# MoBA's first two key blocks as a fifth pair of seven block products, with two of its sums made at the end of the first FFN

**Trace summary.** One profiled execution on the slowest core, in us unless ns is written; L12 is line 12 of the kernel. 1 busy time (PEld: TensorE's weight loads), 2 busy tenths in 40 slices (PEclk: granted clock), 3 DMA queues, 4 the chain that ended last, 5 costly groups with the idle time before them and its releaser, 6 DMA issues.

```text
span 937.1 us, 16357 instructions
## 1 busy us (share of the span) xinstructions
PE 929.0 (99%) x6546; PEld 868.2 (93%) x6546; DVE 820.2 (88%) x1854; ACT 279.2 (30%) x628; POOL 1.4 (0%) x8
## 2 busy tenths in 40 slices
PE   9999999999999999999999999999999999999997
PEld 8889999999999998889999999999898888898886
DVE  5779999999999988779999999998899985899963
ACT  1032122222222011263122221220424563624561
POOL 0000000000000000000000000000000000000000
PEclk9999999999999999999999999999999999999999
DMA  9952555464544750757254555546962428443101
GB/s 351 403 190 81 193 190 203 145 238 168 238 166 146 247 231 9 296 210 286 94 198 170 213 191 214 185 156 215 353 227 95 164 92 285 154 155 106 33 1 46
DMA packets 36573, 171.88 MB, mean 183 GB/s; under 512 B 5000, under 2 KB 8592, under 8 KB 23056
## 3 DMA queue, kind: packets, MB, share of 16 engines
q1 hardware_dynamic: 34976, 168.94, 49.1%
q10 hardware_dynamic: 1520, 1.89, 0.6%
HBM read 169.74 MB, written 2.64 MB: 184 GB/s over the span
## 4 chain that ended last, share of the span: by engine, by line
PE 99%; DMA 0%; DVE 0%; issue 0%; ACT 0%; DVEq 0%
PE bank L1353 29%; PE bank L1425 15%; PE bank L1073 10%; PE bank L1745 6%; PE bank L1511 5%; PE bank L1138 4%; PE bank L1731 3%; PE bank L1331 3%; PE bank L1145 3%; PE bank L1609 2%; PE bank L1628 2%; PE bank L1119 2%; PE bank L1551 1%; PE bank L1085 1%; PE bank L1677 1%; PE bank L1657 1%
## 5 line engine op out<-in xcount | busy, mean ns | idle before, releaser
L1425 PE MATMUL bank<-work,fring 128*128 128x128 f32 x1008 | 115.5, 275 | 0.0
L1425 PEld LDWEIGHTS bank<-work,fring 128*128 128x128 f32 x1008 | 114.0, 192 | 0.0
L2598 DVE SCALAR_TENSOR_TENSOR work<-work,cols 128x256 f32<-128x256 f32 x240 | 98.9, 479 | 1.0 <-ACT work L925 0.5
L1353 PE MATMUL bank<-sq,fring 128*128 128x128 f32 x640 | 84.2, 275 | 0.0
L745 ACT ACTIVATE work<-work,cols 128x256 f32<-128x256 f32 x88 | 48.0, 594 | 104.7 <-DVE work L2326 92.3
L1353 PE MATMUL bank<-ring,fring 128*128 128x128 f32 x640 | 78.0, 275 | 0.0
L1353 PE MATMUL bank<-sq,ring 128*128 128x128 f32 x640 | 78.0, 275 | 0.0
L1353 PEld LDWEIGHTS bank<-sq,fring 128*128 128x128 f32 x640 | 77.7, 192 | 0.0
L1353 PEld LDWEIGHTS bank<-ring,fring 128*128 128x128 f32 x640 | 74.7, 192 | 0.0
L1353 PEld LDWEIGHTS bank<-sq,ring 128*128 128x128 f32 x640 | 74.7, 192 | 0.0
L2339 DVE SCALAR_TENSOR_TENSOR work<-work,cols 128x256 f32<-128x256 f32 x176 | 71.5, 478 | 0.0
(11 more groups left out here) (433 smaller groups left out, 1748.0 us busy)
## 6 DMA issues: line engine op xcount, KB each, us to landing
ring<-in_ring SPq DMA_DIRECT2D x60, 1024.0 KB, 7.0
fring<-in_up SPq DMA_DIRECT2D x44, 1024.0 KB, 7.0
ada_w<-in_ada SPq DMA_DIRECT2D x48, 512.0 KB, 6.4
fring<-in_down SPq DMA_DIRECT2D x44, 512.0 KB, 4.8
ring<-in_ring SPq DMA_DIRECT2D x2, 800.0 KB, 5.7
ring<-in_first SPq DMA_DIRECT2D x3, 512.0 KB, 6.2
bias_skewed<-bias_rows SPq DMA_DIRECT2D x1, 1536.0 KB, 13.9
consts<-in_consts SPq DMA_DIRECT2D x1, 1185.5 KB, 10.0
```

Source lines behind the costliest of these rows:

```text
L1353: last = mm(bank[:, P * at:P * (at + 1)], w[:, k, P * c:P * (c + 1)], x[:, k, :], start=(k == 0), stop=(k == 3))
L1425: last = mm(bank[:, at + P * c:at + P * (c + 1)], w[:, P * c:P * (c + 1)], x, start=(i == 0 and at == 0 and c == 0), stop=(i == FF_STEPS - 1),
L2598: marks[c] = link(v.scalar_tensor_tensor(b_y[:, c, :], b_a[:, c, tap:tap + T], col("conv_w_2", 124 * l + 4 * tap + c), b_y[:, c, :], ALU.m ...
```

**Starting point.**

| | before |
|---|---|
| median of 3 runs | 939.52 us (938.94 to 939.89) |
| profiled execution, its own time | 938.87 us |
| its span | 937.1 us |
| TensorE (PE) busy | 929.0 us, 99% |
| VectorE (DVE) busy | 820.2 us, 88% |
| ScalarE (ACT) busy | 279.2 us, 30% |
| granted TensorE clock, mean | 0.999 |
| chain that ended last | PE 99% |

**Task.**

```python
h = h + conv_ffn(h, f_norm[0], f_w_up[0], f_conv_w[0], f_conv_b[0], f_w_down[0])
...
kv = rmsnorm(h, kv_norm) @ w_kv                    # 256x1024 by 1024x2048
k, v = split(kv, 2)
k = apply_partial_rope(rmsnorm(k by heads, k_norm), cos, sin)
q = apply_partial_rope(rmsnorm((rmsnorm(h, b_norm) @ w_q) by heads, q_norm), cos, sin) * 128 ** -0.5
o = softmax(causal(q @ k.T)) @ v                   # 8 heads of 128
h = h + o @ w_o
```

**Patch.** Blocks 16 and 17 become a fifth pair, in front of the other four, which move up by one. Its sums have a buffer of their own in `work`, and one x difference goes into `nwt`. Of its sums, VectorE makes the x difference during the second half of the FFN's last down products, and two sums of weights (`first_terms`) just ahead of the FFN's last `down_out`; the two other sums of weights follow after the other x differences. The order of the seven products of the new pair differs from that of the others. The sum of squares for the norm moves into the new pair, the turning of 1/rms into tokens into the second pair, and `residual_norm`, the weight sums of the second pair and Newton's step are put in a new order. The new pair's results are summed on VectorE before the x of the queries is made. Semaphore counts shift with it (hunks that only shift counts are left out).

```diff
@@ -173,16 +173,19 @@
         m_e = [W(8704, 9088), W(9088, 9472), lny[:, 0:384], nwt[:, 0:384]]
         m_pt = [W(9472 + 384 * i, 9856 + 384 * i) for i in range(2)]
         m_y = three(W(0, 2048), DC)
-        A_PAIRS = ((18, 19), (20, 21), (22, 23), (24, 25))
-        A_BANK = ((6, 2, 3, 4), (6, 5, 0, 1), (7, 2, 3, 4), (6, 7, 0, 1))
-        A_FIRST = ((0, T), (T, 2 * T), (0, T), (0, T))
+        A_PAIRS = ((16, 17), (18, 19), (20, 21), (22, 23), (24, 25))
+        A_BANK = ((3, 0, 1, 5), (6, 2, 3, 4), (6, 5, 0, 1), (7, 2, 3, 4), (6, 7, 0, 1))
+        A_FIRST = ((0, T), (0, T), (T, 2 * T), (0, T), (0, T))
         A_TURN_BANK = (5, 2, 3, 4)
         A_RAW = 10240
         a_all = fring[:, :, :, :].rearrange("p a b c -> p (a b c)")
-        a_s1, a_s2, a_sl = [[a_all[:, 3072 * i + 1024 * j:3072 * i + 1024 * j + 1024].rearrange("p (k n) -> p k n", k=4)
-                             for i in range(2)] for j in range(3)]
+        early_sums = [three(W(9096 + 1024 * j, 10120 + 1024 * j), 4) for j in range(3)]
+        a_s1, a_s2, a_sl = [[early_sums[j]] +
+                            [a_all[:, 3072 * i + 1024 * j:3072 * i + 1024 * j + 1024].rearrange("p (k n) -> p k n", k=4)
+                             for i in (0, 1, 0, 1)] for j in range(3)]
         a_t = [[a_all[:, 6144 + 2048 * i + 512 * j:6656 + 2048 * i + 512 * j].rearrange("p (k n) -> p k n", k=4)
                 for j in range(4)] for i in range(2)]
+        a_t[0][0] = three(nwt[:, :], 4)
         M_PAIRS = ((2, 3), (4, 5), (6, 7), (8, 9), (10, 11))
         K_BANK = ((2, 3), (4, 5))
         V_BANK = ((6, 4, 5, 3), (6, 2, 0, 7))
...
@@ -761,7 +764,7 @@
 
             squares(2)
             root(3, 3, 3, pb[7][:, 0:T], D)
-            banks = {0: 0, 1: 1, 10: 6, 11: 7}
+            banks = {10: 6, 11: 7}
 
             def rows_out(s):
 
...
@@ -794,23 +797,23 @@
 
                 act.wait_ge(S("m_raw"), 9 + i)
                 raw = a_all[:, A_RAW:A_RAW + 1024].rearrange("p (j b n) -> p j b n", j=2, b=TB)
-                dst, at = ((a_kt, 512), (a_qt, 0), (a_qt, 512), (a_v, 0))[i]
+                dst, at = ((a_kt, 0), (a_kt, 512), (a_qt, 0), (a_qt, 512), (a_v, 0))[i]
                 for b in range(TB):
                     nc.scalar.activation(three(dst[:, b, at:at + 512], 2), raw[:, :, b, :],
                                          ACT.Copy, scale=rcol[:, b:b + 1]).then_inc(S("tok_out"), 2)
 
+            pair_out(0)
             act.wait_ge(S("rcol_done"), 2)
-            rows_out(0)
-            rows_out(1)
-            pair_out(0)
             pair_scaled(0)
-            head_squares(0)
             pair_out(1)
             pair_scaled(1)
+            head_squares(0)
             pair_out(2)
             pair_scaled(2)
+            pair_out(3)
+            pair_scaled(3)
             head_squares(1)
-            pair_out(3)
+            pair_out(4)
             def turned_out(i, m):
 
                 act.wait_ge(S("a_turned"), 4 * i + m + 1)
...
@@ -1481,53 +1484,58 @@
                         mm(bank[:, P:T], v(1, n - 2), pt[:, T:DIAG], start=False, stop=True)\
                             .then_inc(S("o_done"), 1)
 
-            token(16, pb[0], xg, x_ready=xg_ready(16))
-            ss(3, pb[7][:, 0:T])
-            token(17, pb[1], xg)
-            pe.wait_ge(S("rstd_done"), 4)
-            token_rstd(pb[7])
-            def pair_of(i, waits, ready):
+            def pair_of(i, waits, order=(0, 1, 6, 2, 3, 4, 5)):
 
                 val, gate = [slot8(n) for n in A_PAIRS[i]]
-                x, t = (xg, a_t[0]) if i in (0, 3) else (a_xq, a_t[1])
+                x, t = (xg, a_t[0]) if i in (0, 1, 4) else (a_xq, a_t[1])
                 x11, x12, x21, x22 = x[:, 0:4, 0:P], x[:, 0:4, P:T], x[:, 4:8, 0:P], x[:, 4:8, P:T]
-                factors = ((val[:, 0:4], x11), (val[:, 4:8], x21), (a_s2[i % 2], t[1]), (a_s1[i % 2], t[0]),
-                           (gate[:, 0:4], t[2]), (a_sl[i % 2], x22), (gate[:, 4:8], t[3]))
+                factors = ((val[:, 0:4], x11), (val[:, 4:8], x21), (a_s2[i], t[1]), (a_s1[i], t[0]),
+                           (gate[:, 0:4], t[2]), (a_sl[i], x22), (gate[:, 4:8], t[3]))
                 first, second, third, fourth = [pb[n] for n in A_BANK[i]]
                 lo, hi = A_FIRST[i]
                 places = (first[:, lo:hi], second[:, 0:T], second[:, T:2 * T], third[:, 0:T], third[:, T:2 * T],
                           fourth[:, 0:T], fourth[:, T:2 * T])
-                for n in (0, 1, 6, 2, 3, 4, 5):
+                for n in order:
                     if n in (0, 6):
                         arrived(pe, A_PAIRS[i][n // 6])
                     if n == 1:
                         waits()
-                    if n == 6:
-                        pe.wait_ge(S("t_ready"), 6 if i in (0, 3) else 7)
+                    if i == 0 and n == 3:
+                        pe.wait_ge(S("early_sum"), 1)
+                    if n == (6 if i > 0 else 4):
+                        pe.wait_ge(S("t_ready"), 6 if i in (0, 1, 4) else 7)
                     if n == 2:
                         pe.wait_ge(S("s_ready"), 18 + i)
                     w, x = factors[n]
                     for k in range(4):
+                        if i == 0 and n in (0, 1):
+                            pe.wait_ge(S("xg_ready"), 17 + 4 * n + k)
                         last = mm(places[n], x[:, k, :], w[:, k, :], start=(k == 0), stop=(k == 3))
                     if n == 2:
                         last.then_inc(S("three_done"), 1)
+                        if i == 0:
+                            ss(3, pb[7][:, 0:T])
+                    if i == 1 and n == 6:
+                        pe.wait_ge(S("rstd_done"), 4)
+                        token_rstd(pb[7])
                 last.then_inc(S("product"), 2)
 
-            pair_of(0, lambda: None, None)
+            pair_of(0, lambda: None, order=(0, 3, 1, 4, 6, 2, 5))
+            pair_of(1, lambda: pe.wait_ge(S("p1_out"), 33))
             pe.wait_ge(S("xq_ready"), 8)
-            pe.wait_ge(S("p1_out"), 33)
-            pair_of(1, lambda: pe.wait_ge(S("tok_out"), 4), None)
+            pe.wait_ge(S("p1_out"), 34)
+            pair_of(2, lambda: pe.wait_ge(S("m_raw"), 9))
             pe.wait_ge(S("rcol_done"), 2)
-            pair_of(2, lambda: pe.wait_ge(S("m_raw"), 9), None)
-            pe.wait_ge(S("m_raw"), 10)
-            pair_of(3, lambda: pe.wait_ge(S("p1_out"), 35), None)
+            pair_of(3, lambda: pe.wait_ge(S("m_raw"), 10))
+            pe.wait_ge(S("m_raw"), 11)
+            pair_of(4, lambda: pe.wait_ge(S("p1_out"), 36))
 
             def turn_heads(i, src, groups=range(4)):
 
                 pe.wait_ge(S("rot_done"), i + 1)
                 for m in groups:
                     if i == 0 and m == 0:
-                        pe.wait_ge(S("m_raw"), 11)
+                        pe.wait_ge(S("m_raw"), 12)
                     if i == 1:
                         pe.wait_ge(S("turn_out"), m + 1)
                     for c in range(2):
...
@@ -2422,40 +2430,59 @@
                 for i in range(6, FF_STEPS):
                     down_sums(f, 1, i)
                     ada(1 if i < FF_STEPS - 1 else 2 + f)
+                    if f == 0 and i == 6:
+                        dve.wait_ge(S("xg_ready"), 20)
+                        v.tensor_tensor(a_t[0][0], xg[:, 0:4, P:T], xg[:, 0:4, 0:P], ALU.subtract)
+                if f == 0:
+                    first_terms(0, "early_sum")
                 down_out(1)
                 for m in range(2, 4):
                     onward(m)
 
+            def first_terms(i, early=None):
+
+                for n in A_PAIRS[i]:
+                    arrived(dve, n)
+                if i >= 3:
+                    product(dve, A_PAIRS[i - 2][1])
+                val, gate = [slot8(n) for n in A_PAIRS[i]]
+                ins = v.tensor_tensor(a_s1[i], gate[:, 0:4], gate[:, 4:8], ALU.add)
+                if early is not None:
+                    ins.then_inc(S(early), 1)
+                    n = None
+                else:
+                    n = link(ins)
+                v.tensor_tensor(gate[:, 0:4], val[:, 0:4], gate[:, 0:4], ALU.subtract)
+                return n
+
             ffn(0, 1, 2)
 
 
-            def x_terms(x, t):
+            def x_terms(x, t, known=0):
 
                 x11, x12, x21, x22 = x[:, 0:4, 0:P], x[:, 0:4, P:T], x[:, 4:8, 0:P], x[:, 4:8, P:T]
-                n = link(v.tensor_tensor(t[0], x12, x11, ALU.subtract))
+                if known == 0:
+                    n = link(v.tensor_tensor(t[0], x12, x11, ALU.subtract))
                 v.tensor_tensor(t[2], x22, x12, ALU.subtract)
-                after(n)
+                if known == 0:
+                    after(n)
                 then(v.tensor_tensor(t[1], x22, t[0], ALU.subtract))
                 v.tensor_tensor(t[3], x21, t[1], ALU.subtract).then_inc(S("t_ready"), 1)
 
+            def second_term(i):
```

(67 more changed lines are left out.)

**Outcome.** Run time stayed within half a per cent, up by 0.34%.

| | before | after |
|---|---|---|
| median | 939.25 us (938.92 to 939.89, 8 runs) | 942.57 us (941.28 to 944.01, 8 runs) |
| ratio | | 1.0034, 95% interval 1.0023 to 1.0045 |
| profiled execution, its own time / span | 938.87 / 937.1 us | 942.77 / 941.0 us |
| TensorE busy | 929.0 us | 930.2 us |
| VectorE busy | 820.2 us | 827.4 us |

The account below looks back on a forecast made before the run. It took TensorE to bound this stage; 1.7 us saved there would turn into a stall on later VectorE sums and late scores. 939.5 plus about 2.3 gave 941.8 us, range 939.2 to 943.0.

Parts of the forecast that it names:

- The saving on TensorE: New fifth pair's products: 56 records instead of 64, at about 0.216 us each, saving 1.7 us and no more.
- The early sums: Two sums in VectorE's 2.63 us wait at the end of the FFN, claimed nearly free.
- The lateness of VectorE: VectorE reaches its last weight term about 3.6 us later, at 391.5 instead of 387.9.
- waiting for the turned scale: In VectorE's new pair work: about 0.9 us of new waiting, against 1.48 us of old waiting that goes.
- its 2.6 and 0.9: VectorE's added output sums, two of 512 columns and three of 256 (2.6 us), and new waiting for the scale (0.9).
- The stall: TensorE at VectorE's last weight term: the 1.9 us slack becomes some 3.3 us of stall, net 1.6 us slower.
- 0.9 us of waiting ahead of the scores: Last output sums, 0.94 us ahead of the first scores before, follow squares moved 3.5 us, so they delay the scores.
- some 2.5: First scores start some 2.5 us late, nothing behind gives it back; the sum takes about 2.3.

**Why the prediction was right: VectorE's chain sets the end of the stage.**

The change made the kernel 3.3 us slower, 942.57 us against 939.25 (ratio 1.0034, interval 1.0023 to 1.0045). The forecast was 941.8 us with a range from 939.2 to 943.0.

**Main cause.** VectorE, not TensorE, decides when this stage ends, and the change gave it more to do than it took from TensorE. VectorE finished the last pair's last sum of weights 3.80 us later than before; TensorE stalled 3.30 us for it, ran the next 8 records 1.75 us more slowly, and had saved 1.34 us till then, so the scores came 3.7 us late. With the new pair's output sums left out on VectorE (so without the keys of the first two blocks), and its copy of the scale moved to where it need not wait, the kernel took 938.54 us, 4.0 us less than with the change whole, although every product, load and weight sum of the change was still there; the stall was gone.

**The saving on TensorE: right, and an upper bound.** The forecast counted 8 records of 0.216 us, 1.7 us. The record count fell by 8. Of the 1.73 us, 0.39 were lost inside the new pair, 0.28 of them in one wait for an x difference made behind the FFN's last sums. The forecast had nothing for these.

**The early sums: right.** They were said to fit into VectorE's wait at the end of the FFN. That wait fell from 2.63 to 0.32 us and nothing after it moved.

**The lateness of VectorE: right, 3.6 us forecast, 3.80 measured at the last weight sum.** The terms are two weight sums of 1.22 us, output sums of about 2.5, and 1.14 us of waiting for the turned scale (0.9 forecast), less one x difference of 0.7 and a wait of 1.48 that fell away: 3.9. The forecast's own terms, with its 2.6 and 0.9, add up to 3.8 and not to the 3.6 that it took. VectorE's sums took 0.41 us for 256 columns, 0.69 for 512 and 1.22 for 1024. The Trainium skill, on its page "VectorE: DVE Perf Modes", section "The TRN2 errata", gives a float32 tensor_tensor a fixed part beside a part by length, 691 ns at 512 columns; the trace agrees with 0.69 us.

**The stall: right in kind, and its size partly by luck: 3.3 us forecast, 3.3 measured from where TensorE would have gone on.** The forecast had VectorE 3.6 us late and TensorE 1.7 us early against a slack of 1.9 (3.4, put at some 3.3); it was 3.80 late, 1.34 early and 1.89 of slack, and the two errors cancel. It is not a matter of the order of the last sums alone: with the last pair's weight sums made first, the stall at that place vanished, and in its trace TensorE waited 2.7 us and 1.0 us further on instead, for the rotated heads and for the last output sums; that kernel took 941.97 us. A slack used up in a serial chain shows up at the next place where the chains meet. The same bounds what a later wait would give: only the last of the four products behind the stall reads the sum that TensorE waits for, but the scores cannot start before VectorE's last output sums, and with matmuls of ones run through the wait the scores came only 0.8 us earlier before they met those sums. An estimate from this is 0.8 us to gain at most; no run moved the wait.

**The term that was missed: the clock.** The forecast let TensorE go on at full speed behind its stall. The granted clock was 0.50 there, the 1.2 GHz level, after 3.1 us without work, and 8 records took 3.48 us instead of 1.73. With matmuls of ones run through the wait the clock stayed at 1.00 and the kernel took 941.50 us. The Trainium skill tells on its page "TensorE: Matmul & The Clock Gate", section "HAM oscillation", of a matmul kernel whose waits of about 3 to 5 us between bursts of matmuls brought the engine back at its lower clock; the trace agrees, 0.50 behind the wait of 3.1 us, and shows it behind a shorter one than that section tells of, 0.51 in the wake of 2.0 us.

**The term that did not come: 0.9 us of waiting ahead of the scores.** The forecast had the scores wait for VectorE's last output sums, which would come 3.5 us late. They came 3.80 us late, but the slow clock had made TensorE later still, 0.86 us behind them, and so took the place of that wait. With the clock kept up the wait appeared, 0.84 us. The two terms are not added: the clock's 1.75 us stands where the forecast had 0.9. That and the 0.39 us lost in the new pair make the scores 3.72 us late where the forecast had some 2.5, which it then took as 2.3 in its sum without a reason; of the 3.72 the median shows 3.3. So the forecast's mechanism held, and the term that it had too small is what TensorE loses behind the stall.

**What the loss consists of, from the runs.** Copying the scale where VectorE need not wait takes 1.1 us off (941.50 us); leaving the output sums out as well takes 3.0 us more (938.54 us). That is together more than the loss, since in the trace of this last kernel 0.7 us of TensorE's saving shows at the scores. The second difference includes the slow clock, which goes with the stall. Moving the weight sums changes only where TensorE waits.

**What to carry to other kernels.**

A busy share of 99% on TensorE does not mean that work taken off it is gained. Read at every meeting of the two chains how long the other engine's result had been there before it was needed (here, in the kernel before, 1.9 us at the last weight sum and 0.9 us at the scores). That slack has to cover both the time by which TensorE comes earlier and the time by which VectorE comes later. At the scores TensorE alone would have come 1.34 us earlier against 0.94 us of slack, so even with VectorE only 0.2 us later than before (the new pair's output sums left out) it waited 0.63 us. Price a new stall of TensorE at its length and at the slow records behind it, and see which of later waits the slow records only replace.

**What the runs showed that was not expected.**

The granted clock fell behind quite short waits, and not always at once. Behind 3.1 us without work, in the changed kernel, it was 0.50 from the first record on and back at 1.00 some 3.5 us later. Behind a wait of 2.0 us (the scale copied later), the engine busy before and after it, the clock was at 1.00 for about the first 1.4 us of work and then at 0.51. It may not come in every execution: of that kernel's eleven, the two with a mean granted clock of 0.999 took 940.56 and 940.64 us, the nine with 0.997 took 941.26 to 942.49. With the wait moved ahead of the attention by making the last pair's weight sums first (2.7 us, 12 short transposes, then 1.0 us) it was at 0.50 from 406.2 to about 412 us in the profiled execution; that execution took 944.61 us, the kernel's four others 941.25 to 942.06. Where TensorE was kept at work through the wait, 11 executions lay within 941.13 to 941.92 us; the changed kernel's 8 lay within 941.28 to 944.01. That the clock makes this scatter is likely, as the mean granted clock of the changed kernel's executions went from 0.998 in the shortest to 0.996 in the longest, but it is not shown by a run of its own.
